# First token sums one chunk earlier with their reciprocal moved, and a denser third tile in the SSD mixer of a two-layer trunk

### What does this kernel compute?

```python
for l in range(DEPTH):                               # 2 layers, D_MODEL 2048, D_FF 8192
    h = rms_norm(x, norm1)
    aq, ak, av, iq, ik, iw, bq, bk, bv, cz, cxbc, cdt = split(h @ w_in)
    o_a = dsa_attend(...)                            # top-k attention with a light indexer
    o_b = band_attend(...)                           # banded attention with a relative bias
    o_c = ssd_mixer(cz, cxbc, cdt, ...)              # conv, chunked scan, then the gate:
    #   g = y * silu(z); g = g * rsqrt(mean(g*g, per group of 256) + eps); out = g * gate_norm
    x = x + concat([o_a, o_b, o_c]) @ w_out
    x = x + square(relu(rms_norm(x, norm2) @ w_up)) @ w_down
return rms_norm(x, final_norm)
```

### Which lines change?

The matmuls that spread the first layer's token sums over the partitions run after the sixth chunk rather than the seventh. The reciprocal that makes the first norm's `rstd` stands in VectorE's program right behind the split of slot 8, in both layers, rather than at the head of the first unit's read-out in slot 9. In the SSD mixer's last tile the four groups are due in four consecutive slots (1, 2, 3, 4 instead of 1, 2, 4, 5), its state's store one slot earlier, the gate two slots earlier, and the four group norms 1, 3, 4 and 6 slots behind their square roots instead of 1, 2, 3 and 4; the last of them keeps its slot.

```diff
             due["tile", t] = at + 6 * t
         for g in range(C_GROUPS):
-            due["y", t, g] = at + 6 * t + (1, 2, 4, 5)[g]
-        due["so", t] = at + 6 * t + 6
-    due["gate"] = at + 19
+            due["y", t, g] = at + 6 * t + ((1, 2, 3, 4) if t == 2 else (1, 2, 4, 5))[g]
+        due["so", t] = at + 6 * t + (5 if t == 2 else 6)
+    due["gate"] = at + 17
     due["gsum"] = due["gate"] + 1
     due["grms"] = due["gate"] + 2
     for g in range(C_GROUPS):
-        due["gnorm", g] = due["grms"] + 1 + g
+        due["gnorm", g] = due["grms"] + (1, 3, 4, 6)[g]
...
-                if l == 0 and slot == 6:
+                if l == 0 and slot == 5:
                     spread_sums("ssq0")
...
-                if q == 0:
-                    make_rstd(l, 0)
                 if kind != "xbc":
...
                 if slot > (2 if l else 4):
                     split_chunk(l, q, c)
+                if slot == CHUNKS:
+                    make_rstd(l, 0)
```

### Where does the old version spend its time?

One profiled execution on the slowest core, in us unless ns is written; L12 is line 12 of the kernel. 1 busy time (PEld: TensorE's weight loads), 2 busy tenths in 40 slices (PEclk: granted clock), 3 DMA queues, 4 the chain that ended last, 5 costly groups with the idle time before them and its releaser, 6 DMA issues.

```text
span 3041.4 us, 52411 instructions
## 1 busy us (share of the span) xinstructions
PE 3010.9 (99%) x20759; PEld 2975.2 (98%) x20759; DVE 1678.8 (55%) x2081; ACT 1154.1 (38%) x1368; POOL 143.6 (5%) x146
## 2 busy tenths in 40 slices
PE   8999999999999999999999999999999999999997
PEld 7999999999999999999999999999999999999997
DVE  4585777764444444344556757787544444543544
ACT  4344544343333233233333446444333333333333
POOL 2000000010000000000110000002000000000001
PEclk9999999999999999999999999999999999999999
DMA  7554454454454454454454544544444444544542
GB/s 243 147 152 132 141 154 138 135 149 148 149 152 147 151 148 148 152 146 150 149 155 139 161 138 143 145 130 145 146 151 149 148 152 146 151 148 148 152 146 89
DMA packets 236372, 449.69 MB, mean 148 GB/s; under 512 B 23312, under 2 KB 23792, under 8 KB 236256
## 3 DMA queue, kind: packets, MB, share of 16 engines
q1 hardware_dynamic: 228928, 426.30, 46.4%
q0 software_dynamic: 7152, 21.71, 2.3%
q10 hardware_dynamic: 176, 0.07, 0.0%
HBM read 436.19 MB, written 12.89 MB: 148 GB/s over the span
## 4 chain that ended last, share of the span: by engine, by line
PE 69%; issue 29%; DVE 1%; POOLq 1%; ACT 0%; DVEq 0%; DMA 0%; ACTq 0%; SPq 0%; PEldq 0%
PE G L732 21%; PE G L733 21%; PE G L734 21%; PE M L764 1%; PE M L1033 0%; PE M L1017 0%; PE M L780 0%; PE M L854 0%; POOLq L555 0%; PE M L835 0%; PE M L917 0%; PE M L860 0%; PE M L990 0%; DVE TB L1863 0%; POOLq L558 0%
## 5 line engine op out<-in xcount | busy, mean ns | idle before, releaser
L1431 DVE TENSOR_TENSOR raw_parts<-raw,whi 128x1024 fp32r<-128x1024 f32 x800 | 1003.5, 1271 | 805.8 <-ACT whi L1152 790.5
L1152 ACT ACTIVATE whi<-raw 128x1024 fp32r<-128x1024 f32 x800 | 844.8, 1059 | 1396.3 <-PE G L734 1380.7
L732 PE MATMUL G<-X_parts,whi 128*128 128x320 f32 x3840 | 1200.0, 312 | 2.9 <-DVE U L1523 2.9
L734 PE MATMUL G<-X_parts,raw_parts 128*128 128x320 f32 x3840 | 1188.2, 309 | 0.0
L733 PE MATMUL G<-X_parts,whi 128*128 128x320 f32 x3840 | 1188.0, 309 | 0.0
L732 PE MATMUL G<-U_parts,whi 128*128 128x320 f32 x2560 | 793.1, 310 | 3.9 <-DVE raw_parts L1431 3.9
L734 PE MATMUL G<-U_parts,raw_parts 128*128 128x320 f32 x2560 | 791.0, 309 | 0.0
L733 PE MATMUL G<-U_parts,whi 128*128 128x320 f32 x2560 | 791.0, 309 | 0.0
L732 PEld LDWEIGHTS G<-X_parts,whi 128*128 128x128 f32 x3840 | 722.5, 188 | 6.7 <-issue 3.1
L733 PEld LDWEIGHTS G<-X_parts,whi 128*128 128x128 f32 x3840 | 722.5, 188 | 0.8
L734 PEld LDWEIGHTS G<-X_parts,raw_parts 128*128 128x128 f32 x3840 | 722.1, 188 | 0.0
(11 more groups left out here) (274 smaller groups left out, 1234.4 us busy)
## 6 DMA issues: line engine op xcount, KB each, us to landing
raw<-in_w_up SPq DMA_DIRECT2D x256, 512.0 KB, 3.7
raw<-in_w_down SPq DMA_DIRECT2D x256, 512.0 KB, 3.6
raw<-in_w_in SPq DMA_DIRECT2D x224, 512.0 KB, 3.6
raw<-in_w_out SPq DMA_DIRECT2D x64, 512.0 KB, 3.7
MIX<-decay_rows POOLq DMA_DIRECT2D x16, 256.0 KB, 4.4
U<-in_x_prompt SPq DMA_DIRECT2D x4, 512.0 KB, 7.7
out_y_prompt<-U SPq DMA_DIRECT2D x8, 256.0 KB, 3.3
bias_ext<-XC POOLq DMA_DIRECT2D x2, 768.0 KB, 5.2
```

The lines of the kernel that those rows point to most:

```text
L732: pe.matmul(out, hi, xh, start=(i == 0 and k == 0), stop=False)
L734: mm = pe.matmul(out, lo, xh, start=False, stop=(c == part[1] - 1 and k == KC - 1))
L1152: act.activation(whi[:, c % 4, :, :], raw[:, c, :, :], ACT.Copy).then_inc(high_done.sem, 1)
L1431: dve.tensor_tensor(wlo[:, c, :, :], raw[:, c, :, :], whi[:, c % 4, :, :].bitcast(F32), ALU.subtract)\
```

### What were the times without the change?

| | before |
|---|---|
| median of 3 runs | 3041.29 us (3040.74 to 3043.94) |
| the profiled execution: time / span | 3043.27 us / 3041.4 us |
| TensorE matmul busy | 3010.9 us (99%) |
| VectorE busy | 1678.8 us (55%) |
| ScalarE busy | 1154.1 us (38%) |
| DMA | 449.69 MB, mean 148 GB/s |
| mean granted TensorE clock | 0.997 |

### Did it help?

The kernel needs nearly the same time, 0.29% more.

The changed kernel takes 3050.63 us (median of 10 runs, 3049.61 to 3053.0) where the kernel before takes 3041.76 us beside it (10 runs, 3039.42 to 3044.09). The ratio is 1.0029, 95% interval 1.0021 to 1.0038: it became slower by 0.3%, 8.9 us on the medians.

A forecast was written before the change was run, and what follows sets the result against it. TensorE was taken as 99% busy with unchanged weight products, so only stalls could be won: 3041.3 - 4.4 - 3.9 + 1.0 = 3034.0 us, between 3031.0 and 3038.5.

The forecast's parts named there:

- Unit 1's wait for the reciprocal goes, 2.9 us and 1.5 us of lower clock: Unit 1 starts late behind the 2.15 us reciprocal; earlier sums and reciprocal win 4.4 us, once, nothing in layer 1.
- The two waits of 2.0 us for a split go: In each layer four consecutive group norms leave VectorE behind and TensorE waits for splits; removing this wins 3.9 us in all.
- The new order starts two slots earlier and leaves two slots free between them, so both waits should go.: Group norms in each layer: the new slots were to remove both waits for splits, 3.9 us in all.
- Allowance of 0.5 us a layer for the denser third tile: Third tile's groups follow slot by slot beside the first residual sum; late PSUM read-outs may cost 0.5 us a layer.
- The strongest way to the other side, 3050.6 us: Denser third tile makes TensorE wait for VectorE at two places in each layer, 4.4 us each; chance of slower 0.05.

### Why was the prediction wrong?

The forecast was a gain of 7.3 us, to 3034.0 us; measured was a loss of 8.9 us. The main cause: the new table puts three group norms, some 4.65 us of VectorE each, between two of its residual sums, where the old one had two, and it does so in a stretch from which it also takes 4.3 us of TensorE's work. TensorE can't go on to the next group of chunks until the second sum has read the PSUM banks. So 18.9 us of VectorE's program stood against 14.1 us of TensorE's, and TensorE stood still for 6.5 and 6.2 us, once in each layer, 12.7 us in all. Moving one of the three norms by one slot, in front of the first sum, took the kernel from 3050.6 to 3038.4 us; putting the fourth norm between them as well took it to 3059.6 us.

**Unit 1's wait for the reciprocal goes, 2.9 us and 1.5 us of lower clock.** Right by the trace: the wait is gone and the clock stays full. With this part alone the kernel took 3039.3 us against 3041.3, a gain of 2.0 us with an interval that holds zero, so the times agree with the direction and don't show the 4.4 us.

**The two waits of 2.0 us for a split go.** Right: none is left in the changed kernel. But those 3.9 us were all that the old order cost. It did two norms, then a residual sum on time, then two norms, and paid 2.0 us at the end, in each layer.

**"The new order starts two slots earlier and leaves two slots free between them, so both waits should go."** This is the step that failed: the forecast took from it that VectorE would never be late, and put the price of the new order at nothing. It counted norms per slot, and not norms between the points at which TensorE is held to VectorE. The points that bind here are the residual sums, every fourth slot. The old table had two norms behind one and two behind the next; the new one has one, then two in the next slots, all between the same two sums, and one left for later. Starting earlier did not help either: VectorE takes its work in order, so before the first of those sums it sat idle for 6.39 us, to 527.32, waiting for TensorE's matmuls, while ScalarE had finished all four square roots, the input of the norms, at 523.3. The Trainium skill, page "TensorE: Matmul & The Clock Gate", section "Architectural detail: the array is 16× 32×32, not 1× 128×128", says in a line on queues that ScalarE and VectorE are strictly first in, first out. The 6.39 us of idleness beside a norm whose input was ready agree.

The same step left out a second thing that the earlier gate does. It moved the gate's sums of squares, 4.3 us of TensorE's own work, out of that stretch. TensorE's time between the two sums fell from 18.4 to 14.1 us, while VectorE's work behind the first sum rose from 14.1 to 18.9 us. With the gate early and the norms in their old slots TensorE waited 1.6 us for the sum in each layer, and the kernel took 3040.1 us.

Neither move costs much by itself, and together they do. The old order had some 2.5 us to spare: VectorE was idle for 1.7 us in the stretch, and by the changed kernel's rows TensorE stops only when the sum is 0.8 us late (the second sum started at 548.77, 7.35 us behind 527.32 + 14.1, and the wait was 6.5 us). As an estimate from these rows, the earlier gate alone gives a wait of 4.3 - 2.5 = 1.8 us (measured 1.6), both together 4.65 + 4.3 - 2.5 = 6.45 us (measured 6.5 and 6.2), and the third norm alone would give 4.65 - 2.5 = 2.15 us. No run shows the last.

**Allowance of 0.5 us a layer for the denser third tile.** Not needed. With that tile dense and the gate and norms as before the kernel took 3037.7 us, and TensorE waited for nothing new. The worry was put in the wrong place: TensorE did not wait for the residual sum beside which the third tile was squeezed (507.54 us in the first layer).

**The strongest way to the other side, 3050.6 us.** Its time is the measured one, but by chance: it supposed four waits of 2.9 us, each with 1.5 us of lower clock behind it, in the third tile. The runs show two, of 6.5 and 6.2 us, in the gate's norms.

The account by the traces: 12.7 us of new waits and 1.45 and 2.15 us of lower clock behind them, less 3.9 us for the splits and 4.4 us for unit 1, is 8.0 us. VectorE's work for the final norm starts 8.0 us later in the changed kernel (3025.52 us against 3017.51), which fits; what follows took 1.6 us less in that execution, so that the two profiled spans differ by 6.4 us only. The medians differ by 8.9 us, within an interval of 6.4 to 11.6 us.

### What carries over to other kernels?

When work of a helper engine is moved, first mark the points at which the bottleneck engine is held to it (a PSUM bank freed, a chunk split), then add up for each stretch between two such points both sides: what the helper must do in order, and what the bottleneck has to do meanwhile. "Spread over more slots" says nothing if a point lies among the slots. Where an in-order engine sits idle before such a point with the next piece's input ready, put that piece in front of it. Work taken from the bottleneck engine's own stretch is slack taken from the helper, so two moves that each look cheap have to be added up together.

### What did the runs show of the hardware?

The price of a short wait of TensorE is not fixed. With the denser tile and the old norms it waited 1.97 us for a split in each layer, at the same place; behind the wait of the first layer (work taken up at 555.33) the granted clock fell to the lower level (1.2 GHz), behind that of the second it stayed at the upper one (2.4 GHz). Windows of that kernel:

```profile
554.00:556.00 2.00, 0.67 (x4) 0.94 0.59 186
556.00:558.00 2.00, 2.00 (x9) 0.50 0.20 76
```

```profile
2040.00:2065.00 25.00, 23.03 (x157) 1.00 0.44 137
```

The kernel before had both waits and a granted clock of 1.00 behind both. Over the seven traces nine waits of TensorE for VectorE in the group norms' stretch lasted 1.96 to 1.98 us: behind four the clock fell, behind five it did not. Behind the five of 1.53 to 1.63 us there it never fell. The Trainium skill's page "TensorE: Matmul & The Clock Gate", section "What's actually happening", calls the chip's look at TensorE's activity free-running, so that where a change of clock falls depends on the phase; the two equal waits with unequal ends agree.

How long the lower clock lasts behind a restart is not fixed either: 3.1 us behind the wait of 6.5 us in the first layer of the changed kernel, 4.65 us behind the 6.2 us in its second.

The clock goes with the spread of the times. Of 38 executions of the kernel before, the 18 with a mean granted clock of 0.998 took 3038.7 to 3041.4 us, the 13 with 0.997 took 3041.3 to 3044.1, and the 7 with 0.996 took 3043.3 to 3045.7. Which waits made the difference in each is not shown, since only one execution of each kernel has a trace.
